# A different order of emission for the sparse attention stage: score product ahead of transposes, and earlier splits

## What was changed

Nothing is computed otherwise; only `PLAN` is ordered anew. In the loop "sc" of piece i and the preparation of queries come ahead of "tp" of piece i - 5. Before the loop, "split" is emitted ahead of "soft" of the first half and two fills earlier; the second half's "pc" entries come two fills later; "qa" and "qb" of tiles 0 and 1 are all ahead of the loop (before, "qb" of tile 1 was in its iteration 2), and one more fill is emitted ahead of the loop (61, not 60, of 100).

```diff
@@ -413,27 +413,26 @@
-        PLAN += F(13) + [("half", 0), ("half_exp", 0), ("soft", 0)] + F(14, 22) + [("split", 0)] + F(22, 37)
+        PLAN += F(13) + [("half", 0), ("half_exp", 0)] + F(14, 20) + [("split", 0)] + F(20, 22) + [("soft", 0)] + F(22, 37)
...
-        PLAN += [("ka", 0), ("ka", 1)] + F(48, 51) + [("kb", 0), ("kb", 1)] + F(51)
-        PLAN += [("pc", 4), ("pc", 5)] + F(52) + [("pvc", 4), ("pc", 6)] + F(53) + [("pvc", 5), ("pc", 7)] + F(54) + [("pvc", 6)]
-        PLAN += [("mk", 1), ("pvc", 7), ("qa", 0)] + F(55, 57) + [("qb", 0)] + F(57, 60) + [("qa", 1)]
-        rest = fills[60:]
+        PLAN += [("ka", 0), ("ka", 1)] + F(48, 51) + [("kb", 0), ("kb", 1)] + F(51, 54)
+        PLAN += [("pc", 4), ("pc", 5)] + F(54) + [("pvc", 4), ("pc", 6)] + F(55) + [("pvc", 5), ("pc", 7), ("qa", 0)] + F(56)
+        PLAN += [("pvc", 6), ("mk", 1), ("pvc", 7), ("qb", 0)] + F(57, 59) + [("qa", 1)] + F(59, 61) + [("qb", 1)]
+        rest = fills[61:]
...
-        PREP = {2: ("qb", 1)}
-        PREP |= {TILE_AT[m - 1] + d: (kind, m) for m in range(2, TB) for kind, d in (("qa", 1), ("qb", 4))}
+        PREP = {TILE_AT[m - 1] + d: (kind, m) for m in range(2, TB) for kind, d in (("qa", 1), ("qb", 4))}
...
             if i - LAG_SCALE in ROW_END:
                 PLAN.append(("scale", ROW_END[i - LAG_SCALE]))
-            if 0 <= i - LAG_T < NPC:
-                PLAN.append(("tp", i - LAG_T))
             if i < NPC:
                 PLAN.append(("sc", i))
             if i in PREP:
                 PLAN.append(PREP[i])
+            if 0 <= i - LAG_T < NPC:
+                PLAN.append(("tp", i - LAG_T))
             if i - LAG_EXP in ROW_END:
                 PLAN.append(("exp", ROW_END[i - LAG_EXP]))
```

## The program it belongs to

```python
s = jnp.einsum('bqhgd,bnhd->bhgqn', qb, k_cmp).astype(f32) * scale        # compressed keys
p_cmp = jax.nn.softmax(s, axis=-1) * ok
imp = jnp.einsum('bhgqn,ns->bhqs', p_cmp, overlap)                         # picks blocks of 32 keys
_, idx = lax.top_k(score, top_k)
...
s = jnp.einsum('bqhgd,bhqkld->bhgqkl', qb, k_sel).astype(f32) * scale      # "sel": chosen blocks
p = jax.nn.softmax(s, axis=(-2, -1))
o_sel = jnp.einsum('bhgqkl,bhqkld->bqhgd', p.astype(v_sel.dtype), v_sel)
...
s = jnp.einsum('bqhgd,bkhd->bhgqk', qb, kb).astype(f32) * scale            # "win": window of keys
p = jax.nn.softmax(s, axis=-1)
o_win = jnp.einsum('bhgqk,bkhd->bqhgd', p.astype(vb.dtype), vb)
o = g[..., 0:1] * o_cmp + g[..., 1:2] * o_sel + g[..., 2:3] * o_win
```

## Baseline

| | before |
|---|---|
| median of 3 runs | 1380.73 us (1376.51 to 1380.79) |
| the profiled execution, its time | 1376.33 us |
| its span | 1374.6 us |
| TensorE busy | 1311.0 us (95%) |
| VectorE, ScalarE, GpSimd busy | 799.1 (58%), 517.1 (38%), 602.1 us (44%) |
| share of the last chain by engine | PE 87%, DVE 7%, ACT 3% |
| TensorE busy and granted clock, 400 to 450 us | 46.99 us, 1.00 |
| 450 to 500 us | 40.84 us, 0.88 |
| 500 to 550 us | 48.28 us, 0.91 |
| 550 to 600 us | 47.04 us, 1.00 |
| 600 to 650 us | 44.49 us, 1.00 |
| 650 to 700 us | 45.18 us, 0.93 |

### One profiled run, no edit

One profiled execution on the slowest core, in us unless ns is written; L12 is line 12 of the kernel. 1 busy time (PEld: TensorE's weight loads), 2 busy tenths in 40 slices (PEclk: granted clock), 3 DMA queues, 4 the chain that ended last, 5 costly groups with the idle time before them and its releaser, 6 DMA issues.

```text
span 1374.6 us, 18689 instructions
## 1 busy us (share of the span) xinstructions
PE 1311.0 (95%) x7157; PEld 1056.0 (77%) x7157; DVE 799.1 (58%) x1289; ACT 517.1 (38%) x990; POOL 602.1 (44%) x395
## 2 busy tenths in 40 slices
PE   6999889999999989999999999999999999999998
PEld 5888556789787667666678888878888888888887
DVE  5896676633644876676626241287444543479952
ACT  6322554400122345554511110365445554463441
POOL 4213003134542310111148645267776777757662
PEclk9999999999999979999999999999999999999999
DMA  7530101031201310000155634151222211155334
GB/s 195 50 57 20 46 1 31 17 70 52 58 20 39 100 31 9 24 24 5 61 166 192 203 111 165 39 184 40 92 77 69 62 54 54 47 189 199 112 113 146
DMA packets 143673, 110.75 MB, mean 81 GB/s; under 512 B 41936, under 2 KB 116048, under 8 KB 143568
## 3 DMA queue, kind: packets, MB, share of 16 engines
q1 hardware_dynamic: 142784, 107.98, 26.8%
q10 hardware_dynamic: 800, 1.57, 0.5%
HBM read 86.33 MB, written 21.63 MB: 79 GB/s over the span
## 4 chain that ended last, share of the span: by engine, by line
PE 87%; DVE 7%; ACT 3%; issue 2%; DMA 0%; SPq 0%; ACTq 0%; DVEq 0%
PE ps L964 24%; PE ps L966 24%; PE ps L965 24%; PE ps L1506 2%; PE ps L1490 2%; PE ps L1222 1%; PE ps L1239 1%; PE ps L1471 1%; PE ps L1252 1%; PE ps L1473 1%; DVE merged L2304 1%; DVE hTl L2062 1%; PE ps L1083 1%; PE ps L1196 1%; PE ps L1422 1%
## 5 line engine op out<-in xcount | busy, mean ns | idle before, releaser
L964 PE MATMUL ps<-hTh,wh 128*128 128x512 f32 x784 | 314.5, 401 | 3.0 <-DVE hTl L2062 2.3
L966 PE MATMUL ps<-hTh,wl 128*128 128x512 f32 x784 | 306.2, 391 | 0.0
L965 PE MATMUL ps<-hTl,wh 128*128 128x512 f32 x784 | 305.9, 390 | 0.0
L924 POOL TENSOR_TENSOR wl<-raw,wh 128x512 fp32r<-128x512 f32 x162 | 235.3, 1459 | 154.7 <-ACT wh L1901 154.7
L828 POOL TENSOR_TENSOR wh<-raw,zero 128x1280 fp32r<-128x1280 f32 (+2 forms) x36 | 79.2, 2200 | 475.3 <-PE ps L966 471.3
L964 PEld LDWEIGHTS ps<-hTh,wh 128*128 128x128 f32 x784 | 147.6, 188 | 38.1 <-issue 9.3
L831 POOL TENSOR_TENSOR wl<-raw,wh 128x1280 fp32r<-128x1280 f32 (+2 forms) x45 | 128.8, 2862 | 103.1 <-ACT wh L1661 100.3
L964 PE MATMUL ps<-wh,hTh 128*128 128x512 f32 (+2 forms) x496 | 173.1, 349 | 0.0
L966 PE MATMUL ps<-wh,hTl 128*128 128x512 f32 (+2 forms) x496 | 173.0, 349 | 0.0
L965 PE MATMUL ps<-wl,hTh 128*128 128x512 f32 (+2 forms) x496 | 172.8, 348 | 0.0
L966 PEld LDWEIGHTS ps<-hTh,wl 128*128 128x128 f32 x784 | 147.3, 188 | 31.9
(11 more groups left out here) (377 smaller groups left out, 2336.8 us busy)
## 6 DMA issues: line engine op xcount, KB each, us to landing
raw<-in_w_in SPq DMA_DIRECT2D x35, 512.0 KB, 4.0
raw<-in_w_up SPq DMA_DIRECT2D x64, 256.0 KB, 2.8
arena<-in_w_down SPq DMA_DIRECT2D x32, 256.0 KB, 3.6
v_down<-arena SPq DMA_DIRECT2D x32, 256.0 KB, 2.6
raw<-v_down SPq DMA_DIRECT2D x32, 256.0 KB, 2.7
raw<-in_w_down SPq DMA_DIRECT2D x24, 256.0 KB, 2.9
merged<-in_x SPq DMA_DIRECT2D x8, 512.0 KB, 6.4
raw<-in_w_out SPq DMA_DIRECT2D x8, 512.0 KB, 3.8
```

Source lines behind the costliest of these rows:

```text
L924: eng.tensor_tensor(wlf[:, w_slot(n)], raw_piece(n), whf[:, w_slot(n)].bitcast(F32), ALU.subtract).then_inc(S("fw_split"), 1)
L964: mm(out_, ah, bh, start=first, stop=False, skip_group_check=True)
L965: mm(out_, ah, bl, start=False, stop=False, skip_group_check=True)
L966: return mm(out_, al, bh, start=False, stop=last, skip_group_check=True)
```

## Forecast, written ahead of the run

The prediction took TensorE to bound the kernel, busy about nine tenths of the sparse stage. Its terms, -3.0 - 4 - 2 - 5 + 8 = -6 us, gave 1375 us, range 1365 to 1388.

## Measured

The kernel now needs 1.0% more time.

The changed kernel takes 1392.04 us (median, 1390.83 to 1393.57) against 1379.17 us of before: a ratio of 1.010 (95% interval 1.0087 to 1.0113). It is 12.9 us slower, where 1375 us was forecast. The profiled execution took 1390.83 us, with a span of 1389.1 us.

The account below looks back on a forecast made before the run.

Parts of the forecast that it names:

- The work is unchanged, the effect is all in waits and clock: Sparse stage: no work is added or removed, so the whole effect is in TensorE's waits and the granted clock.
- In the other half of the 32 two-piece rows I estimate 0.5 us each: +8 us: In the loop, where no value product covers the exponential behind ScalarE's copy, second pieces wait 0.5 us each: +8 us.
- The rival of the prediction: In the loop, second pieces wait about 0.7 us in all 32 rows, +22 us: 1389 us; slower by over 0.3%: 0.27.
- The transposes wait less: -5 us: In the loop, the later transposes wait less for scaling and copy, 5.6 and 5.0 us before: -5 us.
- Ahead of the loop two waits shrink, and the clock falls for less: -9 us: Ahead of and at the loop's start: branch product wait -3.0 us, fourth score product wait -4 us, clock -2 us.
- 4 was counted: At the loop's start, the fourth score product's 6.1 us wait shrinks as VectorE's tile 1 subtraction comes earlier: -4 us.
- The -2 us for the clock: Around the wait at the loop's start, the clock, 0.88 and 0.91, may fall for a shorter time: -2 us.

## Afterwards

### Why the prediction was wrong

**The main cause of the measured outcome.** The change is 12.9 us slower (1392.04 against 1379.17 us) because, in rows of two pieces, it puts the exponential of a row's first piece behind a product that does not need it, and so makes the next product wait. A row here is one head's scores for 128 queries in one branch; from the 33rd of the 96 pieces on it is cut into two. The chain is this. The exponential writes a row into a ring of four spaces in SBUF and therefore waits until the transposes have read what stood there; one wait stands for both pieces of the row, and it names the transposes of the same iteration. The next product, the second piece of the following row, needs the bank that this exponential frees. From those transposes to that product 1.3 us pass in either order. Before, TensorE filled them with a score product of 0.7 us (568.32 to 569.02 us of the span) and four transposes of 0.6 us (569.02 to 569.60). The new order has done the product before and leaves the four transposes for after, so that nothing lies between. Where no product with the values lies there either, in about every second row, TensorE stands still for 1.03 to 1.44 us, and two rows take 8.5 us in place of 7.5 in the middle of the loop. In all, the product's waits for the exponential grew from 3.6 to 23.7 us from 515 us of the span on, while the transposes' waits fell from 10.4 to 5.1 us: 14.8 us net.

The runs bear this out. The swap in the loop alone took 1396.13 us; everything but the swap took 1378.28 us, the time of before. The swap only in iterations whose rows have one piece took 1378.89 us, a ratio of 1.0009 (0.9999 to 1.0019). With the first exponential moved ahead of the copy, and its wait narrowed so that it no longer depended on the transposes of its own iteration, the regular waits went, the two rows took 7.5 us again, and the new order cost 4.1 us over the old order with the same narrowing (1385.73 against 1381.67 us), where without it the cost was 13.8 us (1392.04 against 1378.28 us). So about 10 of the 13.8 us hang on this one dependence.

**Which steps failed.** The forecast of 1375 us added -9 us ahead of the loop, -5 us at the transposes and +8 us at the products. As measured, the part ahead of the loop brought nothing (a ratio of 1.000), the transposes' waits fell by 5.3 us, and the products' waits grew by 20.1 us.

**"The work is unchanged, the effect is all in waits and clock": right.** TensorE was busy for 1311.0 us before and 1310.5 us after.

**"In the other half of the 32 two-piece rows I estimate 0.5 us each: +8 us": the right place, and the term that was mis-sized.** The wait is there where no product with the values covers it, as said: in 17 places, in 15 of them between 1.03 and 1.44 us and not 0.5, 17.3 us together. The exponential alone, 0.68 us, was a duration that could be read; what came on top was the 0.17 us from the start of the copy to the start of the exponential (570.09 to 570.26 us) and the hand-overs between the engines. The wait for the transposes stood in the kernel's text and is not in the prediction, which saw only the order on ScalarE as the link. With the exponential moved ahead of the copy the wait fell only from 1.03 to 0.93 us and the kernel took 1390.16 us, so the copy was not the link.

In the other two of the 17 places, waits of 2.98 and 2.92 us stand at the product where a VectorE instruction was held up beside GpSimd. Before, the first such place cost 1.77 us at the transposes and 0.68 us at the product, 2.45 us: the transposes could run in between. The rival of the prediction, all 32 rows waiting and 1389 us, had the sign right; the wait was longer than its 0.7 us, and it came in half of the rows, so its +22 us lies near the 20.1 us by two errors that offset each other.

**"The transposes wait less: -5 us": right.** From 515 us of the span on they waited 10.4 us before and 5.1 us after, -5.3 us.

**"Ahead of the loop two waits shrink, and the clock falls for less: -9 us": wrong in its yield.** With this part alone the kernel took 1378.28 us, a ratio of 1.000 (0.9987 to 1.0012). The two waits did go down, but others came. The branch product's 3.0 us wait for the low part of the split output is gone; but VectorE now begins its long chain of the compressed softmax later, and the merge that stands behind that chain comes later, so another branch product waits 2.8 us for it, at 428 us of the span. In the second half of the compressed scores the wait at a branch product grew. The product still waits for a merge on VectorE, which begins at 474.02 us (474.35 before); but the two fills and four short entries that lay between the first transposes of the compressed scores and this product no longer do, so TensorE arrives at 469.4 us in place of 472.5 and waits 5.4 us in place of 2.6. Two lines of the timeline of before and two of after show the exchange:

```profile
421.49 0.50 PE L964 MATMUL ps<-br_h,wh 128*128 128x512 f32 x1 [3.01 <-DVE br_l L2069]
...
475.07 0.80 PE L964 MATMUL ps<-br_h,wh 128*128 128x512 f32 x1 [2.60 <-DVE arena L2301]
```

```profile
428.03 0.51 PE L963 MATMUL ps<-br_h,wh 128*128 128x512 f32 x1 [2.80 <-DVE arena L2300]
...
474.74 0.79 PE L963 MATMUL ps<-br_h,wh 128*128 128x512 f32 x1 [5.39 <-DVE arena L2300]
```

At the start of the loop the 6.1 us wait became two, of 1.7 and 2.2 us, a gain of 2.2 us where 4 was counted. The 3.36 us subtraction that the change moves out of the way was long only in that place, beside a GpSimd instruction of 3.20 us (489.79 to 492.99 us); in its new place it took 0.68 us, and the next VectorE instruction beside GpSimd, on 128x1 elements, took 1.84 us instead, ahead of the wait of 2.2 us. So three waits before, 3.0 + 2.6 + 6.1 = 11.7 us, stand against four after, 2.8 + 5.4 + 1.7 + 2.2 = 12.1 us. The step that failed is that a wait seen in the trace was counted as removed without asking what the engine it waited for would then do later. The -2 us for the clock is not borne out: in the two stretches around the start of the loop it went from 0.88 and 0.91 to 0.92 and 0.91 with the whole change, but to 0.90 and 0.89, the same mean as before, with this part alone.

**The clock** did not decide between the two kernels. Its mean over the profiled span was 0.988 in both.

**What stays open.** With the exponential moved and its wait narrowed, the new order still costs 4.1 us over the old one (2.9 us when each is set against the runs of the kernel before beside it). In the two profiles this is not a matter of waits: from 400 to 720 us of the span TensorE's waits sum to 30.7 us with the new order and to 31.4 us with the old. But TensorE was busy for 1316.8 us against 1310.0 us, at a mean granted clock of 0.979 against 0.985. So as far as these two profiles show the rest goes with the clock, and a part of it lies ahead of the loop, where both emit the same order: the first product starts at 493.3 us and at 491.4 us. Whether the new order is what lowers the clock is not shown; no run isolated it. The two edits on ScalarE themselves cost 3 to 4 us in the old order: there the transposes and products waited 19.6 us from 515 us on, 16.4 of them for the later copy, where the kernel with the old order and without these edits has 14.0 us in all.

### What to carry to other kernels

An order in which one engine alternates between producer and consumer work hides another engine's latency by what lies between two dependent instructions; before moving an entry, write down for one steady iteration which instruction each wait names, buffer reuse included, and what is left between it and its user. A wait that guards several writes with the count of the last one ties the first of them to work it does not need. A wait that a new place removes is a gain only if the engine waited for has nothing behind it that someone needs next.

### What the runs showed of the hardware

A VectorE instruction on 128x1 elements took 2.28 us while a GpSimd instruction of 3.26 us ran; elsewhere in the loop the same VectorE line takes 0.16 us. Timeline of the kernel after, at the place of the 2.98 us wait:

```profile
601.65 3.26 POOL L830 TENSOR_TENSOR wl<-raw,wh 128x1280 fp32r<-128x1280 f32 x1
...
602.65 2.28 DVE L2497 TENSOR_TENSOR small<-small 128x1 f32<-128x1 f32 x1
...
607.31 0.39 PE L1470 MATMUL ps<-merged_r 128*128 128x256 f32 x1 [2.98 <-ACT arena L1860]
...
607.75 1.06 PE L1489 MATMUL ps<-ident,arena 128*128 128x128 f32 x4
```

The Trainium skill's page "SBUF — State Buffer", section "Who interferes with whom", says that VectorE and GpSimd share one pair of ports under an exclusive lock, and that a VectorE instruction with two SBUF inputs contends with a GpSimd instruction that reads SBUF, as these two do. The trace agrees: VectorE ends 0.02 us after GpSimd does (604.93 and 604.91 us).

The last line shows the other surprise: behind that wait the same four transposes took 1.06 us and not 0.61 us, and the granted clock, 1.00 in the 50 us before, averaged 0.88 from 600 to 610 us, so for a part of it TensorE was at the lower level, 1.2 GHz and not 2.4. With the part ahead of the loop alone it averaged 0.66 in the same stretch behind waits of 1.77 and 0.68 us; the kernel before, with the same two waits, kept 1.00. Waits of the same length did not always bring the clock down.
